# A 31-tap convolution on VectorE: two tiles in turn, and counts on a semaphore in place of drains

## The diff under test

The two tiles' taps are issued in turn, tile 1 two taps behind tile 0. Each tap but the last raises a semaphore, and the next tap of the same tile waits for the count at which the tap before it was done. In a rotation, the drains are replaced in the same way, and one tap stands before the last addition. The short convolution waits on counts too, and its steps stand between taps in pairs 9, 10 and 14. A branch of VectorE's program that isn't built in this kernel (`2 not in PLAIN_TURNS`) is removed.

```diff
+DVE_STEPS = 2 * (CC_TAPS - 1) + 2 * (SC_TAPS + 1) + 3 * (QB + 1)
...
+                lead = 2
+                tap_order = [(0, t) for t in range(lead)]
+                for t in range(lead, CC_TAPS + lead):
+                    tap_order += [(0, t)] * (t < CC_TAPS) + [(1, t - lead)]
+                tap_done = {}
+                steps = itertools.count(DVE_STEPS * L + 1)
...
                 def convolve(n):
                     for _ in range(n):
-                        i, t = divmod(next(taps), CC_TAPS)
-                        if i == 2:
+                        at = next(taps)
+                        if at >= 2 * CC_TAPS:
                             return
+                        i, t = tap_order[at]
                         y = cc[:, i, :]
                         shifted = up[:, i, t:t + SEQ]
                         w = par(par2, L, i * CC_TAPS + C2_CW + t)
                         if t == 0:
-                            ts(y, shifted, w, par(par2, L, C2_CB + i), ALU.mult, ALU.add)
+                            tap = ts(y, shifted, w, par(par2, L, C2_CB + i), ALU.mult, ALU.add)
                         else:
-                            eng.drain()
-                            last = stt(y, shifted, w, y, ALU.mult, ALU.add)
-                            if t == CC_TAPS - 1:
-                                last.then_inc(q_ccb, 1)
+                            eng.wait_ge(q_step, tap_done[i])
+                            tap = stt(y, shifted, w, y, ALU.mult, ALU.add)
+                        if t == CC_TAPS - 1:
+                            tap.then_inc(q_ccb, 1)
+                        else:
+                            tap.then_inc(q_step, 1)
+                            tap_done[i] = next(steps)
...
                 def short_input(i):
                     eng.wait_ge(s_bank, bank0 + IN_TILES.index(T2_SH + i) + 3)
-                    tt(usc[:, i, 1:1 + SEQ], row(M, T2_SC + i), row(M, T2_SH + i), ALU.mult)
-                    eng.drain()
-                    ts(ysc[:, i, :], usc[:, i, 0:SEQ], par(par2, L, i * SC_TAPS + C2_SW), None, ALU.mult)
+                    tt(usc[:, i, 1:1 + SEQ], row(M, T2_SC + i), row(M, T2_SH + i), ALU.mult).then_inc(q_step, 1)
+                    short_done[i] = next(steps)
 
                 def short_tap(i, t):
-                    eng.drain()
-                    stt(ysc[:, i, :], usc[:, i, t:t + SEQ], par(par2, L, i * SC_TAPS + C2_SW + t), ysc[:, i, :],
-                        ALU.mult, ALU.add)
+                    eng.wait_ge(q_step, short_done[i])
+                    w = par(par2, L, i * SC_TAPS + C2_SW + t)
+                    if t == 0:
+                        tap = ts(ysc[:, i, :], usc[:, i, 0:SEQ], w, None, ALU.mult)
+                    else:
+                        tap = stt(ysc[:, i, :], usc[:, i, t:t + SEQ], w, ysc[:, i, :], ALU.mult, ALU.add)
+                    tap.then_inc(q_step, 1)
+                    short_done[i] = next(steps)
 
                 def short_output(i):
-                    eng.drain()
+                    eng.wait_ge(q_step, short_done[i])
...
                 def rotate(dst, part, tile):
                     eng.wait_ge(s_bank, bank0 + IN_TILES.index(tile) + 3)
-                    eng.stream_shuffle(part[:], row(M, tile), PARTNER2)
-                    tt(dst[:], row(M, tile), cos2[:], ALU.mult)
-                    eng.drain()
-                    tt(part[:], part[:], sin2[:], ALU.mult)
-                    eng.drain()
+                    eng.stream_shuffle(part[:], row(M, tile), PARTNER2).then_inc(q_step, 1)
+                    turned = next(steps)
+                    tt(dst[:], row(M, tile), cos2[:], ALU.mult).then_inc(q_step, 1)
+                    next(steps)
+                    eng.wait_ge(q_step, turned)
+                    tt(part[:], part[:], sin2[:], ALU.mult).then_inc(q_step, 1)
+                    scaled = next(steps)
+                    convolve(1)
+                    eng.wait_ge(q_step, scaled)
                     tt(dst[:], dst[:], part[:], ALU.add).then_inc(q_q, 1)
...
                 split_chunk(in0 + 6)
-                convolve(2)
+                convolve(1)
                 eng.wait_ge(s_const2, 48)
                 rotate_q(0)
                 split_chunk(in0 + 7)
-                convolve(1)
                 rotate_k()
                 split_chunk(in0 + 8)
...
                     if p in (3, 7, 11):
                         rotate_q(p // 4 + 1)
+                    elif p in (9, 14):
+                        short_input(p // 14)
+                        convolve(1)
+                        short_tap(p // 14, 0)
+                        convolve(1)
+                    elif p == 10:
+                        short_tap(0, 1)
+                        convolve(1)
+                        short_tap(0, 2)
                         convolve(1)
                     else:
                         convolve(2)
-                    if p == 9:
-                        short_input(0)
-                    elif p == 10:
-                        short_tap(0, 1)
-                        short_tap(0, 2)
-                    elif p == 14:
-                        short_input(1)
```

More of the change, by code:

```diff
@@ L491, in build @@
         s_out = sem("output_written")
-        s_xa = sem("x_scaled_by_final_norm")
         s_mu = sem("feature_sums_ready")
@@ L502, in build @@
         s_fst = sem("gain_and_bias_sums_ready")
+        q_step = sem("mixer_step_done")
         s_fg = sem("centred_gate_scaled")
@@ L1436, in _ @@
             add_all_squares(4)
[L1438 to L1442, removed]
-                eng.drain()
-                for k in range(KT):
-                    eng.tensor_tensor(x[:, k, :], x[:, k, :], par(par1, 0, C_FIN + k).broadcast_to([P, SEQ]),
-                                      ALU.mult).then_inc(s_xa, 1)
             def layer_norm(i, L, order):
@@ L2186, in layer_norm @@
                 for j, k in enumerate(order):
-                    if j == 0 and n == 0 and 2 not in PLAIN_TURNS:
-                        eng.wait_ge(s_xa, KT)
                     if j >= N_PLAIN:
@@ L2281, in gated @@
                     eng.drain()
+                short_done = {}
                 def short_input(i):
                     eng.wait_ge(s_bank, bank0 + IN_TILES.index(T2_SH + i) + 3)
-                    tt(usc[:, i, 1:1 + SEQ], row(M, T2_SC + i), row(M, T2_SH + i), ALU.mult)
-                    eng.drain()
-                    ts(ysc[:, i, :], usc[:, i, 0:SEQ], par(par2, L, i * SC_TAPS + C2_SW), None, ALU.mult)
+                    tt(usc[:, i, 1:1 + SEQ], row(M, T2_SC + i), row(M, T2_SH + i), ALU.mult).then_inc(q_step, 1)
+                    short_done[i] = next(steps)
                 def short_tap(i, t):
-                    eng.drain()
-                    stt(ysc[:, i, :], usc[:, i, t:t + SEQ], par(par2, L, i * SC_TAPS + C2_SW + t), ysc[:, i, :],
-                        ALU.mult, ALU.add)
+                    eng.wait_ge(q_step, short_done[i])
[6 more added lines that the diff above has]
+                    short_done[i] = next(steps)
                 def short_output(i):
-                    eng.drain()
+                    eng.wait_ge(q_step, short_done[i])
                     eng.wait_ge(s_bank, bank0 + IN_TILES.index(T2_SB + i) + 3)
@@ L2397, in _ @@
                 mixed_lo(5, ps[7][:])
-                assert next(taps) >= 2 * CC_TAPS
+                assert next(taps) >= 2 * CC_TAPS and next(steps) == DVE_STEPS * (L + 1) + 1
                 layer_norm(1, L, p_out * 2, IN_ORDER,
```

## The program it belongs to

```python
def depthwise_conv(x, w):
    k = w.shape[0]
    pad = (k - 1) // 2
    return lax.conv_general_dilated(
        x, w[:, None, :].astype(x.dtype), window_strides=(1,), padding=[(pad, pad)],
        dimension_numbers=("NWC", "WIO", "NWC"), feature_group_count=x.shape[-1])

def hybrid_mixer(x, w_in, sc_conv_w, attn_sink, cc_conv_w, cc_conv_b, cc_ln_g, cc_ln_b, w_out):
    b, s, _ = x.shape
    positions = jnp.arange(s)
    z = x @ w_in
    sc_b, sc_c, sc_h, q, k, v, cc_a, cc_gate = jnp.split(z, IN_OFFSETS, axis=-1)
    y_sc = sc_b * depthwise_conv(sc_c * sc_h, sc_conv_w)          # 3 taps, 256 features
    q = rope(q.reshape(b, s, N_Q_HEADS, HEAD_DIM), positions)     # 8 heads of 64
    k = rope(k.reshape(b, s, N_KV_HEADS, HEAD_DIM), positions)    # 2 heads of 64
    v = v.reshape(b, s, N_KV_HEADS, HEAD_DIM)
    y_att = banded_window_attention(q, k, v, attn_sink)           # blocks of 128, window 128
    u = cc_a * jax.nn.sigmoid(cc_gate)
    u = depthwise_conv(u, cc_conv_w) + cc_conv_b                  # 31 taps, 256 features
    y_cc = jax.nn.silu(layer_norm(u, cc_ln_g, cc_ln_b))
    return jnp.concatenate([y_sc, y_att, y_cc], axis=-1) @ w_out
```

## Where the time went without the edit

| | us |
|---|---|
| time, median of 3 runs (3427.26 to 3429.26) | 3427.65 |
| the profiled execution's own time | 3428.12 |
| its span | 3426.3 |
| TensorE busy (matmuls) | 3392.1 (99%) |
| VectorE busy | 2516.2 (73%) |
| ScalarE busy | 1573.0 (46%) |
| long convolution's taps in the trace | 120 of 0.75 us and 4 first ones of 0.54 us |

### One profiled run, no edit

The page is one execution under the profiler, slowest core; times in us unless marked ns, Lnnn a source line. Parts: engine busy times, 40 slices in busy tenths (PEclk is TensorE's granted clock), DMA queues, the critical chain, the costliest instruction groups (busy, mean ns, idle before and its releaser), DMA issues.

```text
span 3426.3 us, 50765 instructions
## 1 busy us (share of the span) xinstructions
PE 3392.1 (99%) x19622; PEld 2905.6 (85%) x19622; DVE 2516.2 (73%) x3075; ACT 1573.0 (46%) x2135; POOL 432.6 (13%) x305
## 2 busy tenths in 40 slices
PE   9999999999999999999999999999999999999998
PEld 6777889988777788998899876899889988679986
DVE  8888568934988657963796388898288937978954
ACT  5555444423455444432444256544254425664433
POOL 3333010001333210001000110200020003020002
PEclk9999999999999999999999999999999999999999
DMA  3112334333222233332443221333333332124232
GB/s 126 62 62 68 106 122 160 99 117 117 68 68 68 87 122 123 136 121 95 153 139 121 95 74 56 123 117 99 118 122 112 100 128 86 50 83 146 99 123 98
DMA packets 98846, 357.24 MB, mean 104 GB/s; under 512 B 10960, under 2 KB 14544, under 8 KB 96976
## 3 DMA queue, kind: packets, MB, share of 16 engines
q1 hardware_dynamic: 85824, 305.68, 26.7%
q10 hardware_dynamic: 12816, 48.70, 3.8%
HBM read 321.83 MB, written 16.78 MB: 99 GB/s over the span
## 4 chain that ended last, share of the span: by engine, by line
PE 86%; DVE 8%; DVEq 2%; ACT 1%; issue 1%; DMA 1%; POOL 0%; SPq 0%; POOLq 0%; ACTq 0%
PE ps L2414 15%; PE ps L2416 14%; PE ps L2415 14%; PE ps L2475 10%; PE ps L2476 10%; PE ps L2474 10%; PE sc L2414 3%; PE sc L2415 3%; PE sc L2416 3%; DVE cc_out L2270 2%; DVE w_lo L1493 2%; PE ps L2648 1%; PE sc L2720 1%; DVEq L2024 1%; ACT w_hi L749 1%
## 5 line engine op out<-in xcount | busy, mean ns | idle before, releaser
L1493 DVE TENSOR_TENSOR w_lo<-raw,w_hi 128x1024 fp32r<-128x1024 f32 x369 | 480.2, 1301 | 462.7 <-ACT w_hi L749 439.4
L749 ACT ACTIVATE w_hi<-raw 128x1024 fp32r<-128x1024 f32 x369 | 390.1, 1058 | 820.4 <-PE sc L2416 403.9
L2414 PE MATMUL ps<-h_hi,w_hi 128*128 128x512 f32 x1352 | 567.5, 420 | 8.5 <-DVE w_lo L1493 3.2
L2416 PE MATMUL ps<-h_hi,w_lo 128*128 128x512 f32 x1352 | 529.5, 392 | 0.0
L2415 PE MATMUL ps<-h_lo,w_hi 128*128 128x512 f32 x1352 | 528.4, 391 | 0.0
L862 ACT ACTIVATE w_hi<-raw 128x1024 fp32r<-128x1024 f32 x204 | 216.4, 1061 | 386.6 <-PE ps L2476 211.4
L2475 PE MATMUL ps<-h_lo,w_hi 128*128 128x256 f32 x1272 | 359.9, 283 | 0.0
L2474 PE MATMUL ps<-h_hi,w_hi 128*128 128x256 f32 x1272 | 359.8, 283 | 0.0
L2476 PE MATMUL ps<-h_hi,w_lo 128*128 128x256 f32 x1272 | 359.7, 283 | 0.0
L2414 PEld LDWEIGHTS ps<-h_hi,w_hi 128*128 128x128 f32 x1352 | 254.8, 188 | 90.4 <-issue 38.2
L2416 PE MATMUL ps<-hid_hi,w_lo 128*128 (+1 forms) x792 | 308.2, 389 | 0.0
(11 more groups left out here) (383 smaller groups left out, 7570.6 us busy)
## 6 DMA issues: line engine op xcount, KB each, us to landing
raw<-wts SPq DMA_DIRECT2D x471, 512.0 KB, 3.3
S<-wts SPq DMA_DIRECT2D x51, 512.0 KB, 3.3
A<-wts SPq DMA_DIRECT2D x51, 512.0 KB, 3.3
x<-parked ACTq DMA_DIRECT2D x7, 2048.0 KB, 8.7
h_hi<-early_hi ACTq DMA_DIRECT2D x15, 512.0 KB, 4.0
h_lo<-early_lo ACTq DMA_DIRECT2D x15, 512.0 KB, 3.3
parked<-x ACTq DMA_DIRECT2D x24, 256.0 KB, 2.0
parked<-x ACTq DMA_DIRECT2D x3, 2048.0 KB, 8.8
```

The lines of the kernel that those rows point to most:

```text
L749: act(w_hi[:, s].rearrange("p a b -> p (a b)"), raw[:, s, :], ACT.Copy).then_inc(s_whi, 1)
L1493: tt(w_lo[:, s].rearrange("p a b -> p (a b)"), raw[:, s, :], w_hi[:, s].rearrange("p a b -> p (a b)").bitcast(F32), ALU.subtract).then_inc ...
L2414: mm(out, w_hi[:, s, b, :], hi, start=start, stop=False, skip_group_check=True)
L2416: return mm(out, w_lo[:, s, b, :], hi, start=False, stop=stop, skip_group_check=True)
```

## Expected

It took TensorE's waits for VectorE in the two layers' mixers as the bound: 2 x 5.4 = 10.8 us at most, 9.4 us taken since some returns as gaps or waits, giving 3418.2 us, 3414 to 3423.5 us in 8 of 10.

## On the chip

About level: a run takes 0.31% less time than it did.

The changed kernel takes 3417.73 us (median of 8 runs, 3417.05 to 3418.57) where the kernel before took 3428.18 us on the same chip (8 runs, 3427.26 to 3429.68). The ratio is 0.9969, with a 95% interval of 0.996 to 0.9978: 10.4 us less. The profiled execution took 3418.57 us with a span of 3416.8 us, against 3426.3 us before, so the two traces have 9.5 us between them to explain. The granted clock is 0.998 in both.

A forecast was written before the change was run, and what follows sets the result against it.

The forecast's parts named there:

- What VectorE saves counts only where TensorE stands waiting: Mixer of both layers: both engines nearly full (TensorE 27.43, VectorE 27.79 of 30 us), so only savings ending TensorE's waits count.
- The forecast was 9 to 11: VectorE's saving per layer in the mixer: 9 to 11 us, spread over the stage.
- forecast 9: Long convolution's 62 taps per layer: the drain's 0.15 us goes from each, about 9 us of VectorE per layer.
- forecast 2: Rotations and short convolution: about 2 us more of VectorE's time saved per layer.
- 5.4 us of TensorE's waits per layer, nearly all will go; 10.8 us at most, I take 9.4: Mixer waits: 2.6 us rotated queries, 2.0 exponentials, twice 0.4 last tap and split chunk; 2 x 5.4 at most, 9.4 taken.
- The 1.4 us that I took off: Part of the 10.8 us expected to come back as issue gaps or waits of the mixer's last products, leaving 9.4.
- What stays: Time expected to come back after the change: issue gaps or waits of the mixer's last products.
- Two tiles in turn, so that the drain's 0.15 us goes: Long taps: each waits for the tap before last, already ended, so spacing falls from 0.82 to 0.67 us.
- The tap inside the rotation costs 0.67 less 0.3 us, and an earlier start pays for it: Each rotation: queries 0.67 us later, less 0.3 us for drains; maxima starting about 1 us earlier pay for it.
- The way to the other side, "a wait on VectorE's own count costs more than the drain": Rival at VectorE's taps: 0.1 us more per tap, rotation taps delay queries, VectorE sets pace, about 3436 us; slower had 0.04.

## Looking back

### Why the prediction was right

**The main cause.** The kernel got faster because the drains ahead of 60 of the long convolution's taps per layer went. With those drains alone replaced by waits on a count, in the kernel before and in its old order, the time was 3418.56 us, 9.1 of the 10.4 us; with everything else changed but those drains and their order kept, it was 3426.86 us, 1.0 us off, which isn't clear of the noise. With the drains gone VectorE falls behind TensorE less, and TensorE no longer stands waiting for rotated queries, for a pair's exponentials and for the last tap.

**"What VectorE saves counts only where TensorE stands waiting": right.** VectorE's part can be added up in layer 0, from the start of its first tap to the end of its last: this took 102.4 us before and 97.1 us after, with 2.3 and 7.2 us of idle time in it. That is 5.3 us shorter and 4.9 us more of waiting, 10.2 us together. The forecast was 9 to 11. Its parts were less even: the long taps gave 8.8 us of it (forecast 9), and rotations and short convolution 0.9 to 1.4 us (forecast 2). Only the 5.3 us is time won. With a third of the taps left out, 13 us less work per layer, only 1.1 us more came off the whole kernel: beyond 0.7 us per layer, what is left in this stage isn't VectorE's.

**"5.4 us of TensorE's waits per layer, nearly all will go; 10.8 us at most, I take 9.4": right in sum, and in part by luck.** TensorE's stage, from its first scores to the first sum over the convolved tiles, became 4.76 us shorter in layer 0 and 5.09 us in layer 1, 9.5 us between the traces after a start that is 0.39 us later. The waits alone would have given 8.2 us. Layer 0 had 5.0 us of them and not 5.4 us, and 1.1 us stayed in each layer. About 1.5 us more came from a term that the sum didn't have: the same matmuls were busy 80.32 us before and 79.52 us after in layer 0, and 80.27 and 79.56 us in layer 1. No run shows why. The 1.4 us that I took off for new issue gaps or waits of the last products didn't show up: in layer 0 the 80.18 us of the stage are 79.52 us of busy time and the one wait of 0.7 us. So a term that came out too large and one that was missing made up for each other, which is luck.

What stays was named wrongly too. The trace after shows 0.7 us for the third rotated query tile and the old 0.4 us for a split chunk. The first of these comes from VectorE being late around pairs 9 and 10 (a pair is one query tile with one block of tokens; the short convolution's steps stand there). In layer 0 after the change VectorE still waits 0.95 us for the scores of pair 9, but it starts the maximum of pair 10 at 2078.75, 1.0 us after TensorE has ended its scores (2076.80 plus 0.92), and that of pair 11 at 2084.58, 1.1 us after (2082.75 plus 0.70). The rotation stands right behind. The wait goes when a third of the taps are left out, so it is lateness of VectorE; that the short steps make it is read from the timeline, and no run leaves them out.

**"Two tiles in turn, so that the drain's 0.15 us goes": the step that was credited to the wrong part.** The spacing was read rightly: 0.66 us in turn, 0.82 us with drains. But I tied all of the saving to the order. With counts and the tiles one after the other the kernel took 3417.71 us, no slower. Two things were missed. Taps come in pairs between other work, so about half of them follow a split, an inverse, a maximum or the like, and the drain held those too, for results that they don't read: 1.30 against 1.12 us after a split, and 0.25 us after an inverse against 0.07 us in turn and 0.07 to 0.12 us tile by tile. How much of these 0.18 us is the hold and how much the drain instruction's own handling, no run tells. A count ahead of a tap behind a split has long been reached, whatever the order of the tiles. And the turns' own part, 0.78 to 0.66 us where a tap directly follows another, is about 3 us of VectorE per layer (25 times 0.12 us) and falls where VectorE already waits for TensorE. Turns with the drains kept took 3428.58 us.

**"The tap inside the rotation costs 0.67 less 0.3 us, and an earlier start pays for it": right.** From the shuffle to the ready queries the rotation took 2.83 us before (2041.49 to 2044.32) and 3.16 us after. Timeline of VectorE after, third query tile:

```profile
2085.53 0.73 DVE L2312 STREAM_SHUFFLE q_rotation<-M 128x512 f32<-128x512 f32 x1
2086.16 0.67 DVE L2314 TENSOR_TENSOR q_rotated<-M,cos 128x512 f32<-128x512 f32 x1
2086.75 0.68 DVE L2317 TENSOR_TENSOR q_rotation<-q_rotation,sin 128x512 f32<-128x512 f32 x1
2087.35 0.74 DVE L2267 SCALAR_TENSOR_TENSOR cc_out<-cc_padded,par,cc_out 128x512 f32<-128x512 f32 x1
2088.01 0.68 DVE L2321 TENSOR_TENSOR q_rotated<-q_rotated,q_rotation 128x512 f32<-128x512 f32 x1
```

2085.53 to 2088.69 is 3.16 us, 0.33 us longer, though two drains are gone. Where VectorE is still late this is a loss: in the kernel with all but the long taps changed, TensorE's wait for queries in layer 0 grew from 2.2 to 3.3 us (in layer 1 from 2.6 to 2.9 us). In the whole change it is covered by the earlier start in two of three tiles.

**The way to the other side, "a wait on VectorE's own count costs more than the drain": didn't happen.** The dearest form, a wait for the instruction right before, still stood at 0.78 us against 0.82 us. Its price wasn't worked out either: 124 taps by 0.1 us would be 12.4 us, and from 3427.65 to 3436 us it is 8.4 us.

### What to carry to other kernels

A drain waits for everything ahead of it, a count only for what it names: look first at drains that stand behind unrelated work, since a count pays there with no reordering. Price it by start-to-start times, because neither busy time nor the idle column shows a drain. Then compare the saving with what the engine on the other side waits for, here 5.0 and 5.4 us of TensorE's waits in the two layers against 10 us of VectorE's saving, and expect the rest as idle time. That is no exact cap: TensorE's stage shrank by 0.8 us more per layer than its waits did.

### What the runs showed of the hardware

For 128x512 fp32 taps of 0.75 us on VectorE, from start to start: 0.66 us when the next instruction doesn't depend on the tap, 0.78 us when it waits for the tap's own count, 0.82 us with a drain. So the wait for the instruction right before costs nearly what a drain costs (0.12 against 0.16 us), which I hadn't expected to leave the time unchanged. The count itself is free: taps in turn, each raising one, stand 0.66 us apart, and a tap without one was followed by an inverse after 0.67 us. The page "VectorE: DVE Perf Modes" of the Trainium skill says in the section "The DRAIN you can't avoid" that a semaphore after each of eight copies cost nothing extra, and that an instruction that isn't held starts before the pipeline of the one ahead is empty. This case's traces agree with both: 0.66 against 0.67 us with and without a count, and a next start at 0.66 us where the tap lasts 0.75 us.

Under a drain, what the instruction ahead raises does seem to count. Drained taps in turn, raising counts too, stood 0.85 us apart, 0.02 to 0.03 us more than drained taps without counts. The kernel before shows the same step: a drained tap starts 0.07 us after the end of a tap ahead of it, which raises nothing (1.57 less 2 times 0.75), and 0.09 to 0.10 us after the end of a split, which raises a count (2037.76 plus 1.20, to 2039.06). So the counts and not the order of the tiles are the likely cause, though no run changes them alone.
